# Four expert keys scored behind the last gates, and the first value block started from on-chip data

### What is the reference?

```python
def one(xi):
    ...
    sel_s, sel_pos = lax.top_k(cand_s, PEER_TOPK)          # 16 experts per head and token, 8 heads
    idx = jnp.take_along_axis(cand_i, sel_pos, axis=-1)
    gate = jax.nn.softmax(sel_s, axis=-1)
    u = jnp.take(u_tab, idx, axis=0)
    act = jax.nn.gelu(jnp.einsum('nhkd,nd->nhk', u, xi).astype(jnp.float32))
    wgt = (gate * act).astype(xi.dtype)
    return jnp.einsum('nhk,nhkd->nd', wgt, jnp.take(v_tab, idx, axis=0))
```

### What was edited?

Of the 56 keys of `spread_gates` 52 go beside the gate steps (four or three per batch) and four, with the last eight row dots, behind them. Their activations stay on chip, in a buffer that outlives the stage, and become block 0 of the value product; block n is now block n - 1 of before. The values and gates of that block are fetched within `spread_gates`, behind the last stores. In `combine_experts` the splits of the values run four pieces ahead of the other work of ScalarE and VectorE, and the fetches of GpSimd start behind the first four of them.

```diff
+KEYS_BY_GATES = (4, 4, 4, 3, 4, 4, 3, 4, 4, 3, 4, 4, 3, 4)
+DOTS_LAST = 8
...
     def gelu(self, act, n):
         act.wait_ge(self.s_ready, n + 1)
+        if n >= self.n_stored:
+            to = self.kept[:, n - self.n_stored, :]
+        else:
+            to = self.s[:, n % self.out_bufs, :]
+            if n >= self.out_bufs:
+                act.wait_ge(self.s_out[n % self.out_bufs], 16 * (n // self.out_bufs))
...
+class FirstBlock:
...
+    def load_values(self, sp):
+        vs = self.values[block_at(0)].rearrange("p (j d) -> p j d", j=JB)
+        for a in range(2):
+            cols = slice(a * D // 2, (a + 1) * D // 2)
+            sp.dma_start(self.vt[:, :, cols], vs[:, :, cols]).then_inc(self.v_in[a], 16)
+
+    def load_gates(self, sp):
+        sp.dma_start(self.gt, gates_of(self.gates, 0)).then_inc(self.g_in, 16)
+
+
+def block_at(n):
+
+    return (n + NJB - 1) % NJB
...
 spread_gates, VectorE:
+                        key = key_at(tb, r)
+                        if key is not None:
+                            acts.rest(dve, key + 1)
-                        while done * NN < dots.count * (n + 1):
+                        while done * NN < (dots.count - DOTS_LAST) * (n + 1):
                             dots.dot(dve, done)
                             done += 1
+                for key in range(MAIN, KEYS_GATES):
+                    acts.rest(dve, key + 1)
+                    for n in range(DOTS_LAST // first.KEYS):
+                        dots.dot(dve, done)
+                        done += 1
 TensorE:
+                for key in range(MAIN, KEYS_GATES):
+                    acts.score(pe, key)
 ScalarE:
+                for key in range(MAIN, KEYS_GATES):
+                    acts.high(act, key + 2)
+                    acts.gelu(act, key)
 SyncE:
-                acts.store(sp, KEYS_GATES - 2)
-                acts.store(sp, KEYS_GATES - 1)
-                acts.stored(sp)
+                acts.store(sp, MAIN - 2)
+                acts.store(sp, MAIN - 1)
+                first.load_values(sp)
                 for k in range(2):
                     sp.wait_ge(grid_out[k], 16 * (NTB // 2))
+                first.load_gates(sp)
+                acts.stored(sp)
...
 combine_experts, ScalarE:
-                for j in range(JB):
-                    weight_high(0, j)
-                for m in range(NJB * DC):
+                for m in range(LEAD):
+                    value_high(m)
+                for j in range(JB):
+                    weight_high(0, j)
+                for m in range(NJB * DC):
+                    n, c = m // DC, m % DC
+                    value_high(m + LEAD)
+                    if c % 2 == 1 and n + 1 < NJB:
+                        weight_high(n + 1, c // 2)
 GpSimd:
+                pool.wait_ge(v_split, DC // 2)
                 for g in range(NG):
                     fetch(g)
 VectorE:
+                for m in range(LEAD):
+                    value_rest(m)
                 for j in range(JB):
                     weigh(0, j)
                 for j in range(JB):
                     leave(0, j)
                 for n in range(NJB):
                     for j in range(JB):
                         for m in range(n * DC + 2 * j, n * DC + 2 * j + 2):
-                            value_rest(m)
+                            value_rest(m + LEAD)
```

More of the change, by code:

```diff
@@ L1463, with __init__ @@
 class Activities:
-    def __init__(self, st, dr, layer, x, first_key, count, bufs, split_bufs, out_bufs):
+    def __init__(self, st, dr, layer, x, first_key, count, bufs, split_bufs, out_bufs, kept=None, n_kept=0):
         self.x, self.key0, self.count = x, first_key, count
+        self.kept, self.n_stored = kept, count - n_kept
         self.bufs, self.split_bufs, self.out_bufs = bufs, split_bufs, out_bufs
@@ L1494, in stored @@
         for k in range(self.out_bufs):
-            sp.wait_ge(self.s_out[k], 16 * len(range(k, self.count, self.out_bufs)))
+            sp.wait_ge(self.s_out[k], 16 * len(range(k, self.n_stored, self.out_bufs)))
     def high(self, act, n):
@@ L1525, in gelu @@
         act.wait_ge(self.s_ready, n + 1)
-        if n >= self.out_bufs:
-            act.wait_ge(self.s_out[n % self.out_bufs], 16 * (n // self.out_bufs))
-        act.activation(self.s[:, n % self.out_bufs, :], self.ps[:, n % 2, 0:TD], ACT.Gelu_apprx_tanh)\
+        if n >= self.n_stored:
[4 more added lines that the diff above has]
+                act.wait_ge(self.s_out[n % self.out_bufs], 16 * (n // self.out_bufs))
+        act.activation(to, self.ps[:, n % 2, 0:TD], ACT.Gelu_apprx_tanh)\
            .then_inc(self.gelued, 1)
@@ L1588, in dot, with __init__, right, gates_of @@
            .then_inc(self.dotted, 1)
+class FirstBlock:
+    KEYS = JB
+    def __init__(self, st, dr, layer):
+        self.values, self.gates = dr["peer_v"][layer], dr["gates"]
+        def right(name, shape):
+            return st.ctx.enter_context(st.nc.sbuf_tensor(f"{st.name}_{name}", shape, F32, side="right"))
+        self.vt = right("vt", [P, JB, D])
+        self.acts = right("acts", [P, JB, TD])
+        self.grid = right("grid", [P, 2, P, TB])
+        spare = [self.grid[:, k, :, :].rearrange("p j w -> p (j w)") for k in range(2)]
+        self.gt = spare[0][:, 0:NTB * JB * TB].rearrange("p (b n) -> p b n", b=NTB)
+        self.vt_odd = spare[1].rearrange("p (j d) -> p j d", j=JB)
+        self.v_in = [st.sem(f"v_in{a}") for a in range(2)]
+        self.g_in = st.sem("g_in")
+        self.s_in = st.sem("s_in")
+    def load_values(self, sp):
[7 more added lines that the diff above has]
+    return (n + NJB - 1) % NJB
+def gates_of(gates, n):
+    m = block_at(n)
+    return gates[:, :, m * JB * TB:(m + 1) * JB * TB].rearrange("b p n -> p b n")
 def peer(nc, dr, cst, layer, gain, h):
@@ L1614, in peer @@
                 select_experts(nc, dr, cst, layer, nm, q, sel, xn, xs, x_rows, rows, row_gate, row_s)
-            spread_gates(nc, dr, cst, layer, nm, sel, xn, rows, x_rows, row_s)
-        combine_experts(nc, dr, cst, layer, nm, h, rows["v"], row_gate, row_s)
+            first = FirstBlock(outer.enter_context(Stage(nc, f"{nm}v")), dr, layer)
+            spread_gates(nc, dr, cst, layer, nm, sel, xn, rows, x_rows, row_s, first)
+        combine_experts(nc, dr, cst, layer, nm, h, rows["v"], row_gate, row_s, first)
 def select_experts(nc, dr, cst, layer, nm, q, sel, xn, xs, x_rows, rows, row_gate, row_s):
@@ L1868, in _, with spread_gates @@
                     tile(o)
-def spread_gates(nc, dr, cst, layer, nm, sel, xn, rows, x_rows, row_s):
+def spread_gates(nc, dr, cst, layer, nm, sel, xn, rows, x_rows, row_s, first):
     NQ4 = TB // 4
@@ L1879, in spread_gates @@
         gated = st.sb("gated", [P, DEPTH, 4, P])
-        grid = st.sb("grid", [P, 2, P, TB])
+        grid = first.grid
         gp = st.ps("gp", [P, 2, 4, P])
-        acts = Activities(st, dr, layer, xn, KEYS_SELECT, KEYS_GATES, 4, 3, 3)
+        acts = Activities(st, dr, layer, xn, KEYS_SELECT, KEYS_GATES, 4, 3, 3, first.acts, first.KEYS)
         first_dot = DOTS_BY_TILE * (NT - 1)
         dots = RowDots(st, dr, rows["u"], x_rows, row_s, first_dot, NG - first_dot)
-        KB = KEYS_GATES // NTB
+        MAIN = KEYS_GATES - first.KEYS
         NN = NTB * NQ4
@@ L1891, in spread_gates, with key_at @@
         grid_out = [st.sem(f"grid_out{k}") for k in range(2)]
-        AT = [0, 2, 4, 6]
+        def key_at(tb, r):
+            if r % 2 or r // 2 >= KEYS_BY_GATES[tb]:
+                return None
+            return sum(KEYS_BY_GATES[:tb]) + r // 2
         with st.block() as block:
@@ L1913, in _ @@
                                           sel[:, 2, t:t + 1], ALU.is_equal, ALU.mult).then_inc(hot_ready, 1)
-                        if r in AT:
-                            acts.rest(dve, tb * KB + AT.index(r) + 1)
-                        while done * NN < dots.count * (n + 1):
+                        key = key_at(tb, r)
+                        if key is not None:
+                            acts.rest(dve, key + 1)
+                        while done * NN < (dots.count - DOTS_LAST) * (n + 1):
                             dots.dot(dve, done)
                             done += 1
+                for key in range(MAIN, KEYS_GATES):
[3 more added lines that the diff above has]
+                        done += 1
             @block.gpsimd
@@ L1928, in _ @@
                     for r in range(NQ4):
-                        if r in AT:
-                            acts.score(pe, tb * KB + AT.index(r))
+                        key = key_at(tb, r)
+                        if key is not None:
+                            acts.score(pe, key)
                         n = tb * NQ4 + r
@@ L1959, in _ @@
                         n = tb * NQ4 + r
-                        if r in AT:
-                            acts.high(act, tb * KB + AT.index(r) + 2)
+                        key = key_at(tb, r)
+                        if key is not None:
```

(72 more changed lines are left out.)

### What does the profiler show before the change?

How to read it: one execution, slowest core, us unless ns; L and a number is a source line. 1 busy time by engine, 2 the same in 40 slices (tenths; PEclk the granted TensorE clock), 3 DMA queues, 4 the chain that set the end, 5 groups by cost and what they waited for, 6 DMA issues and landing times. The chain is left out here.

```text
span 4603.6 us, 59310 instructions
## 1 busy us (share of the span) xinstructions
PE 4138.4 (90%) x22511; PEld 3754.7 (82%) x22511; DVE 2942.5 (64%) x5801; ACT 1732.2 (38%) x3051; POOL 1370.5 (30%) x838
## 2 busy tenths in 40 slices
PE   5867699999999799999898688899999996999997
PEld 5846599998998699998795476899989896999997
DVE  7754436888887577776322701447988885777774
ACT  4421023335776333333211511123337774333332
POOL 1200134564443222221230120335554442222222
PEclk8985699999999899999898766999999998999999
DMA  2100123556988999995120131135558988999971
GB/s 74 43 20 21 55 73 136 173 183 225 331 330 310 324 306 304 302 305 174 65 74 29 52 120 46 60 109 170 172 181 323 331 331 306 309 309 310 311 244 72
DMA packets 400016, 876.03 MB, mean 190 GB/s; under 512 B 25431, under 2 KB 208535, under 8 KB 395128
## 3 DMA queue, kind: packets, MB, share of 16 engines
q1 hardware_dynamic: 321400, 587.03, 37.3%
q0 software_dynamic: 78336, 285.25, 17.5%
HBM read 742.54 MB, written 129.65 MB: 189 GB/s over the span
## 5 line engine op out<-in xcount | busy, mean ns | idle before, releaser
L189 PE MATMUL p0e_y_ps<-p0e_w,p0e_v_parts 128*128 128x448 f32 x3072 | 639.5, 370 | 35.1 <-DVE p0e_v_parts L172 35.1
L189 PE MATMUL p1e_y_ps<-p1e_w,p1e_v_parts 128*128 128x448 f32 x3072 | 627.6, 367 | 35.9 <-DVE p1e_v_parts L172 35.9
L189 PEld LDWEIGHTS p0e_y_ps<-p0e_w,p0e_v_parts 128*128 128x128 f32 x3072 | 580.1, 189 | 94.4 <-DVE p0e_v_parts L172 35.7
L189 PEld LDWEIGHTS p1e_y_ps<-p1e_w,p1e_v_parts 128*128 128x128 f32 x3072 | 580.6, 189 | 82.8 <-DVE p1e_v_parts L172 36.5
L189 PE MATMUL p1s_s_ps<-p_xn,p1s_u_parts 128*128 128x448 f32 x1728 | 350.9, 364 | 0.0
L189 PE MATMUL p0s_s_ps<-p_xn,p0s_u_parts 128*128 128x448 f32 x1728 | 350.9, 364 | 0.0
L189 PEld LDWEIGHTS p1s_s_ps<-p_xn,p1s_u_parts 128*128 128x128 f32 x1728 | 323.5, 187 | 25.3
L189 PEld LDWEIGHTS p0s_s_ps<-p_xn,p0s_u_parts 128*128 128x128 f32 x1728 | 323.5, 187 | 25.3
L2094 POOL DMA_INDIRECT p0e_fetched<-peer_v_dram,p_row_v x128 | 149.2, 1166 | 505.2 <-DVE p0e_total L2132 474.7
L189 PE MATMUL p0g_s_ps<-p_xn,p0g_u_parts 128*128 128x448 f32 x1344 | 289.4, 371 | 9.2 <-DVE p0g_u_parts L172 9.2
L189 PE MATMUL p1g_s_ps<-p_xn,p1g_u_parts 128*128 128x448 f32 x1344 | 288.8, 371 | 9.1 <-DVE p1g_u_parts L172 9.1
(11 more groups left out here) (624 smaller groups left out, 8351.3 us busy)
## 6 DMA issues: line engine op xcount, KB each, us to landing
p0e_vt<-peer_v_dram SPq DMA_DIRECT2D x64, 1024.0 KB, 6.7
p1e_vt<-peer_v_dram SPq DMA_DIRECT2D x64, 1024.0 KB, 7.5
p0s_ut<-peer_ut_dram SPq DMA_DIRECT2D x72, 512.0 KB, 3.6
p1s_ut<-peer_ut_dram SPq DMA_DIRECT2D x72, 512.0 KB, 3.8
p0g_ut<-peer_ut_dram SPq DMA_DIRECT2D x56, 512.0 KB, 11.8
gates<-p0g_grid SPq DMA_DIRECT2D x14, 2048.0 KB, 7.8
p0e_acts<-activities SPq DMA_DIRECT2D x32, 896.0 KB, 11.1
p0e_gt<-gates SPq DMA_DIRECT2D x32, 896.0 KB, 13.2
```

Source lines behind the costliest of these rows:

```text
L189: last = pe.matmul(out(a), weights(wp).bitcast(F32R), moving(xp, a).bitcast(F32R), start=start and m == 0, stop=stop and m == len(PRODUCTS ...
```

### What were the times without the change?

| what | value |
|---|---|
| time, median of 3 runs | 4620.6 us (4611.71 to 4633.83) |
| profiled execution: its time, its span | 4605.38 us, 4603.6 us |
| TensorE (PE) busy | 4138.4 us, 90% |
| VectorE (DVE) busy | 2942.5 us, 64% |
| ScalarE (ACT) busy | 1732.2 us, 38% |
| GpSimd (POOL) busy | 1370.5 us, 30% |
| mean granted TensorE clock | 0.922 |
| DMA | 876.03 MB, mean 190 GB/s |
| matmuls `p0e_y_ps` (value product, layer 0) | 3072, busy 639.5 us, idle before them 35.1 us |
| matmuls `p1e_y_ps` (value product, layer 1) | 3072, busy 627.6 us, idle before them 35.9 us |

### What was expected?

The prediction took transfers to bound the seam between gate stage and value products: 24 us gained less 9 us of stalls, net 15 us per layer, 30 us in two, gives 4590 us, 8 times in 10 between 4568 and 4609 us.

### What happened to the run time?

The edit saved 0.92% of the run time.

The kernel takes 4572.56 us, the median of five runs (4570.15 to 4578.78), beside 4616.3 us before (4600.01 to 4633.83, five runs): ratio 0.9908, 95% interval 0.9879 to 0.9937, 44 us faster. The profiled execution took 4578.6 us, 27 us less than the profiled one before.

What follows compares the result with a forecast made beforehand.

Steps and rivals of the forecast that it cites:

- net gain of 15 us per layer: Per layer, 24 us gained between gate stage and value products, less 9 us of TensorE stalls in the gate stage.
- the seam: End of the gate stage to first value product, each layer: 37.9 us lost before, 13.5 us remaining after the change.
- Main cause: Between gates and value products TensorE idles 30.87 us for transfers; four keys, 20.4 us of scoring, would cover them.
- The handover: Before the first value product: 8 us of barrier and passes in series, plus 4 us for transfers that may not fit.
- The second wait: In the first value products: 4.24 us lost to the second block's late gates; a lead of four pieces should hide it.
- The price: In the gate stage: four keyless pairs of gate steps stall TensorE about 2.2 us each for ScalarE, 9 us per layer.
- The clock: At the start of the value products: 2.75 us lost in the first 24 matmuls before, 1.5 us of low clock after.

Runs made afterwards that it cites:

- second series: The changed kernel run once more with no edit, beside the same runs of the kernel before: 4575.45 us, ratio 0.9929 (0.9906 to 0.9952).

### Why was the prediction right, and where its steps failed?

The forecast was 4590 us, 30 us less, from a net gain of 15 us per layer. Measured were 44 us less in the first series (29 to 56 by the interval) and 30 us in the second (22 to 43). Over two profiles of the changed kernel, the gate stage, the idle time behind it and the later waits together fell from 426.2 to 413.9 us per layer, 24.5 us in two layers. The value products took 2 to 3 us less per layer as well, because less of them ran at the low clock (see the clock below): 627.6 us busy before and 624.2 to 625.4 us after at the quicker of two paces, 639.5 and 637.4 us at the slower. Together that is about 29 us, the 30 us of the second series and of the forecast. The 14 us by which the first series lies higher are not pinned down: a layer's products ran at either of two paces, 12 us apart, in the same code.

By terms, the forecast had 24 us gained per layer and 9 us paid. Measured were 17.2 us less idle time, 4.6 us of later waits and 2 to 3 us of low clock, some 24 us, against 9.6 us of a longer gate stage. In part this is luck: the forecast put the seam at 37.9 us before and 13.5 us after, where layer 0 shows 39.8 us (30.9 of idle time, 4.2 of the second wait, 4.7 of low clock) and 16.1 us (13.6 and 2.5). Both ends were some 2 us too low, and the difference came out.

**Main cause: right.** The forecast said that the wait between gates and products was one for transfers, and that 20 us of scoring would cover them. The kernel is faster because it does. TensorE's idle time there went from 30.9 us to 13.7 us, the mean of four seams, and VectorE no longer waits for gates. With the fetch of the first block's values and gates alone put back behind the barrier, it was 21.3 and 22.1 us, and ScalarE waited 8.56 us for the values; the kernel took 4583.7 us. One reading was off: the forecast named the gates as the last of the old waits. In layer 0 they came at 1511.6 us, but ScalarE then stood 4.55 us for the values until 1518.95 us, and TensorE started 1.4 us behind that.

**One cause was missed.** The forecast did not count the row fetches among the causes of the old wait; it only asked whether they fit after the change. In the kernel before, with GpSimd's row fetches merely held until four value pieces were split, the idle time fell from 30.9 to 24.3 and 23.9 us, and the kernel's time to 0.9946 of before (0.9921 to 0.9971): 7 us of the idle time came from 4 MB of row fetches beside the block's own 3.8 MB. The Trainium skill, in DMA: Bandwidth & Descriptors, section SWDGE vs HWDGE vs iDMA, says that queues fed by GpSimd and by SyncE are served in turn inside each DMA engine. That fits: block 0's gates ended VectorE's wait 9.3 us behind the stage's first ScalarE instruction with the fetches held, 12.1 us with them free, and the wait of 4.55 us for values behind it was gone. In the changed kernel freeing the fetches changed nothing (11.7 and 15.3 us idle, 4578.7 us), when nothing of that block is left to fetch.

**The handover: right in size, wrong in one term.** It was put at 8 us of barrier and passes in series, plus 4 us because 8.9 MB do not fit under 20.4 us of scoring. The idle time was 12.3 to 14.9 us. But the transfers of values and gates were on time; the barrier waited for GpSimd, whose DRAIN (the record that closes its part of the stage) lasted 12.0 us behind the last row fetch and ended at 1505.9 us, 6.3 us behind the last score at 1499.6 us. That gave back much of what covering the stores had gained, for which the old barrier waited 9.2 us. With all row dots ahead of the last gates, the DRAIN ended some 18.5 us ahead of the last score, and the idle time was 7.96 us in both layers, which is the 8 us of the forecast without its 4. The kernel gained nothing by it (4586.6 us beside 4575.5 us of the changed kernel in the same series): its gate stage took 410.6 and 405.7 us instead of 400.3 us on average.

**The second wait: right that it goes, wrong why.** The forecast credited the lead of four split pieces. With no lead, 0.30 and 1.26 us of the 4.2 and 5.1 us returned; with the fetches free but the lead kept, nothing. What is common to both is that the second block's transfers no longer queue behind the first's; that this is the cause is an inference, for lead and hold were not taken out together.

**The price: right in size, half of it misnamed.** Four pairs of gate steps without a key were to stall TensorE 2.2 us each, 9 us per layer. Such pairs show 2.0 to 2.5 us, each time for ScalarE, and the gate stage went from 390.7 to 400.3 us on average, 9.6 us. With row fetches held, the old stage's same code took 394.3 us, so the price is 6 to 10 us; no run took it by itself. But TensorE's idle time before gate matmuls rose only by 5 us (from 10.8 and 12.4 to 15.3 to 18.0 us), since stalls that the stage had at other places became fewer; the rest is slower work (busy 383.7 us instead of 379.1 us on average), as a key of 5.90 us behind a stall shows where others took 5.11 us, with the granted clock of the stage at 0.98 instead of 0.99.

**The clock: right that it gains, wrong in size.** 2.75 us of low clock at the start were to shrink to 1.5 us. The old start lost more than the 24 matmuls that the forecast looked at: behind the idle time TensorE ran 5.9 us of products at 1.2 GHz, and behind its second wait another 3.4 us, half its speed of 2.4 GHz, so 4.7 us were lost in layer 0; over the first 24.6 us of the products the granted clock was 0.81 and 0.78 in the two layers, waits included. In the changed kernel it is 0.90 in both layers of the first profile and 0.94 and 0.88 in the second, which is 1.5 to 3 us lost. The shorter pause did not spare the first low stretch; what went is the one behind the second wait.

### What carries over to other kernels?

Independent compute placed at the end of a stage pays when the next stage starts with transfers of data that are final by then; count its price where it was taken from, since there it hid another engine's work (here 6 to 10 us paid for 17 us less idle time and 4.6 us of a later wait). Before a kernel is reordered for a wait on a transfer, hold back what runs beside that transfer: one wait in GpSimd's program took 7 us of 31 from the idle time. And look at what each engine does last ahead of a barrier; here a late row fetch on GpSimd, not the large transfers, set the end of the handover.

### What did the runs show of the hardware?

GpSimd's DRAIN at the end of the gate stage lasted 10.98 to 12.2 us behind its last indirect DMA in all 16 seams of the eight profiles, and ended 3.4 us after VectorE had used the row in the changed kernel. It cost nothing where another engine was through later: in the kernel before it ended at 1490.4 us, and SyncE held the barrier until 1498.7 us.

The float32 value products ran a whole stage of 3072 matmuls at about 203 or about 207 ns each from start to start behind their first blocks, at a granted clock of 1.00, in the kernel before as in the changed one, and changed pace between layers and executions of the same code: 12 us per stage. The cause is open.
